# Hybrid decoder step: first projection blocks fed from token rows scaled before they are turned, residual read back in token order, mLSTM normalizer rows handled one weight block sooner

## What was changed

- x in token rows is multiplied by the token norm (VectorE tiles 0 and part of 1, ScalarE the rest of tile 1, GpSimd the 32 sample rows) before TensorE turns it. ScalarE then takes xnH straight from PSUM with the gain as its scale, VectorE xnL from PSUM with gain and subtraction. The copy to xT, the buffer y and the spread of the norm fall away.
- TensorE makes eight 256-column matmuls on constants first. It turns four chunks, then alternates: high halves of block 0 for chunk k, transposes of chunk k + 4. Block 1's high halves follow. Block 0's high half of the weights is made in four quarters.
- The squares and roots are made per tile, tile 1 in two halves. The 15 small loads of gains are issued by ScalarE's queue and not SyncE's.
- x goes to DRAM in token order as soon as it has landed. In the W_out stage four DMAs per chunk fetch it in 32 x 32 blocks, in pieces of 128 bytes, and VectorE turns the blocks.
- The normalizer rows are turned, copied and so ready for their store before the last gate block and not after it.

```diff
@@ -195,7 +195,8 @@
     table2_dram = nc.inline_tensor(table2, "turn_tables").ap()
-    xT_dram = nc.dram_tensor("xT_scratch", (P, KC, T), F32, kind="Internal").ap()
+    x_dram = nc.dram_tensor("x_scratch", (T, D), F32, kind="Internal").ap()
+    x_quads = x_dram.rearrange("(b i) d -> i b d", i=32)
     hb_dram = nc.dram_tensor("hb_scratch", (P, BH, S_P), F32, kind="Internal").ap()
...
@@ -491,7 +492,10 @@
             sqq = x_reg[:, BH * T:BH * T + 4 * T].rearrange("p (s t) -> p s t", s=4)
-            xT = xT_reg[:].rearrange("p (k t) -> p k t", k=KC)
+            x_s2_t = arena("x_s2_t", [P, D], 2 * XB + WB + 4 * KC * P)
+            x_rows = [xT_reg[:, 0:D], xT_reg[:, D:2 * D], x_s2_t[0:N_S, :]]
+            junk = KT[:].rearrange("p h s -> p (h s)")[:, D:2 * D]
+            XG = D // 4
             qr = xT_reg[:, HB * T:].rearrange("p (h t) -> p h t", h=HB)
...
@@ -562,15 +568,10 @@
                     sp.dma_start(x_tok[0:N_S, 2, :], A["x_sample"].rearrange("b s d -> (b s) d")).then_inc(x_in[2], 16)
-                    for t in range(2):
-                        sp.dma_start(x_tok[:, t, :], A["x_prompt"][0, t * P:(t + 1) * P]).then_inc(x_in[t], 16)
-                    sp.wait_ge(rows_zero, 1)
-                    for name, r0, nr in (("g_attn_norm", G_ATTN, 16), ("g_ffn_norm", G_FFN, 16), ("g_mlstm_out", G_ML, 16),
-                                         ("g_q_a", G_QA, 4), ("g_kv_a", G_KVA, 4), ("g_qk_nope_q", G_NQ, 1), ("g_qk_nope_k", G_NK, 1)):
-                        sp.dma_start(rows[r0:r0 + nr, :], A[name][0].rearrange("(c p) -> c p", p=P)).then_inc(rows_in, 16)
-                    for name, r in (("g_qk_rope_q", G_RQ), ("g_qk_rope_k", G_RK)):
-                        for h in range(4):
-                            sp.dma_start(rows[r:r + 1, 32 * h:32 * h + 32], A[name]).then_inc(rows_in, 16)
+                    sp.dma_start(x_tok[:, 0, :], A["x_prompt"][0, 0:P]).then_inc(x_in[0], 16)
+                    for h in range(2):
+                        half = slice(h * D // 2, (h + 1) * D // 2)
+                        sp.dma_start(x_tok[:, 1, half], A["x_prompt"][0, P:2 * P, half]).then_inc(x_in1[h], 16)
@@ -609,8 +610,10 @@
                     chunk(1)
-                    sp.wait_ge(x_cp, KC)
-                    sp.dma_start(xT_dram, xT).then_inc(xT_out, 16)
+                    for landed_ in (x_in[2], x_in[0], x_in1[0], x_in1[1]):
+                        sp.wait_ge(landed_, 16)
+                    sp.dma_start(x_dram[0:S_P].rearrange("(t p) d -> p t d", p=P), x_tok[:, 0:2, :]).then_inc(x_out, 16)
+                    sp.dma_start(x_dram[S_P:T], x_tok[0:N_S, 2, :]).then_inc(x_out, 16)
                     for i in range(2, 6):
@@ -654,36 +657,46 @@
                     pe.wait_ge(id_in, 16)
-                    for t in (2, 0, 1):
-                        pe.wait_ge(x_in[t], 16)
-
-                    def turn_x(c):
-                        need(pe, x_cp, c - 2)
-                        for t, (t0, n) in enumerate(TILES):
-                            tr = pe.transpose(bank[4 + c % 3][:, t0:t0 + n], x_tok[0:n, t, c * P:(c + 1) * P], ident[0:n, 0:n])
-                        tr.then_inc(x_t, 1)
-                    for c in range(3):
-                        turn_x(c)
+                    for _ in range(8):
+                        pe.matmul(bank[2][:, 0:2 * P], ident, cst[:, 0:2 * P], start=True, stop=True)
                     pe.wait_ge(rows_in, 16 * 15)
                     pe.transpose(bank[3][:, 0:60], rows[:], ident[0:60, 0:60]).then_inc(vec_t, 1)
-                    pe.wait_ge(x_rw, 1)
-                    for t, (t0, n) in enumerate(TILES):
-                        mm = pe.matmul(bank[7][:, t0:t0 + n], rw[0:n, t * P:(t + 1) * P], ident[0:n, 0:n], start=True, stop=True)
-                    mm.then_inc(x_rb, 1)
-                    for c in range(3, KC):
-                        turn_x(c)
-
-                    def half(n, k):
+
+                    def turn_x(c, tiles):
+                        if c % 4 == 0:
+                            g = c // 4
+                            for t in tiles:
+                                if t == 1:
+                                    pe.wait_ge(x_sc1a if g % 2 else x_sc1, g // 2 + 1)
+                                else:
+                                    pe.wait_ge(x_sc2 if t else x_sc0, g + 1)
+                        for t in tiles:
+                            t0, n = TILES[t]
+                            tr = pe.transpose(bank[4 + c % 4][:, t0:t0 + n], x_rows[t][0:n, c * P:(c + 1) * P], ident[0:n, 0:n])
+                        if 1 in tiles:
+                            tr.then_inc(x_t, 1)
+                    for c in range(4):
+                        turn_x(c, (0, 2))
+                    for c in range(4):
+                        turn_x(c, (1,))
+
+                    def high_half(n, k):
                         out_ = bank[n][:, 0:T]
...
                     for k in range(KC):
+                        if k == 12:
+                            pe.wait_ge(w_hi, 1)
+                        elif k % 4 == 0:
+                            pe.wait_ge(x_wh, k // 4 + 1)
                         pe.wait_ge(x_L, k + 1)
-                        for n in range(2):
-                            if k == 0:
-                                pe.wait_ge(w_hi, n + 1)
-                            half(n, k)
+                        high_half(0, k)
+                        if k + 4 < KC:
+                            turn_x(k + 4, (0, 2, 1))
+                    pe.wait_ge(w_hi, 2)
+                    for k in range(KC):
+                        high_half(1, k)
                     for n in range(2):
@@ -699,7 +712,6 @@
                         if n == 4:
-                            pe.wait_ge(x_re, 1)
                             latent_sums(0, bank[7])
@@ -751,7 +763,6 @@
                         return y[:, p % 2, :]
-                    pe.wait_ge(x_cp, KC)
                     pe.wait_ge(cst_in, 16)
@@ -961,34 +972,49 @@
                 def _(act):
+                    act.wait_ge(x_one, 1)
+                    act.activation(rc[:, 0:1], ssx[:, 5:6], ACT.Sqrt)
+                    act.wait_ge(rows_zero, 1)
+                    for name, r0, nr in (("g_attn_norm", G_ATTN, 16), ("g_ffn_norm", G_FFN, 16), ("g_mlstm_out", G_ML, 16),
+                                         ("g_q_a", G_QA, 4), ("g_kv_a", G_KVA, 4), ("g_qk_nope_q", G_NQ, 1), ("g_qk_nope_k", G_NK, 1)):
+                        act.dma_start(rows[r0:r0 + nr, :], A[name][0].rearrange("(c p) -> c p", p=P)).then_inc(rows_in, 16)
+                    for name, r in (("g_qk_rope_q", G_RQ), ("g_qk_rope_k", G_RK)):
+                        for h in range(4):
+                            act.dma_start(rows[r:r + 1, 32 * h:32 * h + 32], A[name]).then_inc(rows_in, 16)
                     act.wait_ge(id_in, 16)
-                    act.wait_ge(x_one, 1)
-                    junk = KT[:].rearrange("p (t h) s -> p t (h s)", t=2)
-                    for i, t in enumerate((2, 0, 1)):
-                        n = TILES[t][1]
-                        act.wait_ge(x_in[t], 16)
-                        need(act, x_ss, i - 1)
-                        act.activation(junk[0:n, i % 2], x_tok[0:n, t, :], ACT.Square, accum_out=ssx[0:n, t:t + 1]).then_inc(x_ss, 1)
+                    act.wait_ge(x_in[0], 16)
+                    act.activation(junk, x_tok[:, 0, :], ACT.Square, accum_out=ssx[:, 0:1]).then_inc(x_ss, 1)
+                    act.wait_ge(x_ss, 1)
+                    act.activation(ssx[:, 0:1], ssx[:, 0:1], ACT.Sqrt, scale=1.0 / D, bias=eps).then_inc(x_rt, 1)
+                    act.wait_ge(x_in1[0], 16)
+                    act.activation(junk[:, 0:D // 2], x_tok[:, 1, 0:D // 2], ACT.Square, accum_out=ssx[:, 1:2]).then_inc(x_ss, 1)
+                    act.wait_ge(x_s2, 1)
+                    act.activation(ssx[0:N_S, 2:3], ssx[0:N_S, 2:3], ACT.Sqrt, scale=1.0 / D, bias=eps[0:N_S]).then_inc(x_rt, 1)
+                    act.wait_ge(x_in1[1], 16)
+                    act.activation(junk[:, D // 2:], x_tok[:, 1, D // 2:], ACT.Square, accum_out=ssx[:, 3:4]).then_inc(x_ss, 1)
                     act.wait_ge(x_ss, 3)
-                    act.activation(ssx[:], ssx[:], ACT.Sqrt, scale=1.0 / D, bias=eps).then_inc(x_rt, 1)
-
-                    def copied(c):
+                    act.wait_ge(x_b1, 1)
+                    act.activation(ssx[:, 3:4], ssx[:, 3:4], ACT.Sqrt, scale=1.0 / D, bias=ssx[:, 4:5]).then_inc(x_rt, 1)
+                    act.wait_ge(x_rc, 3)
+                    for g in (1, 3):
+                        act.activation(x_rows[1][:, g * XG:(g + 1) * XG], x_tok[:, 1, g * XG:(g + 1) * XG], ACT.Copy, scale=ssx[:, 3:4]).then_inc(x_sc1a, 1)
+
+                    def first_high(g):
+                        if g == 0:
+                            act.wait_ge(w_landed[0], 16)
+                        part = slice(g * 4 * P, (g + 1) * 4 * P)
```

(118 more changed lines are left out.)

## What the kernel has to compute

```python
def rmsnorm(x, g):
    r = lax.rsqrt(jnp.mean(x * x, axis=-1, keepdims=True) + EPS)
    return x * r * g

def layer(x, ...):
    xn = rmsnorm(x, g_attn_norm)
    z = xn @ w_in            # 2048 -> mLSTM q,k,v,o,i,f, MLA latents, rotary key, two gates
    h_a, C, n, m = mlstm_branch(...)   # chunkwise, returns state matrix C and normalizer n
    h_b = attend(...)                  # MLA over paged latents
    merged = sigmoid(gate_a) * (h_a @ w_branch_a) + sigmoid(gate_b) * (h_b @ w_branch_b)
    x = x + merged @ w_out             # the residual x is added here
    f = conv_ffn(rmsnorm(x, g_ffn_norm), ...)
    return x + f, (c_kv, k_rope, C, n, m, conv_new)
```

## The kernel as it stood

| | |
|---|---|
| time, median of 3 runs | 2819.42 us (2818.06 to 2820.32) |
| the profiled execution's own time | 2820.87 us |
| its span | 2818.9 us |
| TensorE (PE) busy | 2757.3 us, 98% |
| VectorE (DVE) busy | 1622.2 us, 58% |
| ScalarE (ACT) busy | 1299.5 us, 46% |
| mean granted clock of TensorE | 0.995 |
| DMA | 393.54 MB, mean 140 GB/s |
| residual load of a chunk, issue to landing | median 5.5 us |

### Profiler output for the unedited kernel

The page is one execution under the profiler, slowest core; times in us unless marked ns, Lnnn a source line. Parts: engine busy times, 40 slices in busy tenths (PEclk is TensorE's granted clock), DMA queues, the critical chain, the costliest instruction groups (busy, mean ns, idle before and its releaser), DMA issues. The chain is left out here.

```text
span 2818.9 us, 54170 instructions
## 1 busy us (share of the span) xinstructions
PE 2757.3 (98%) x19290; PEld 2618.5 (93%) x19290; DVE 1622.2 (58%) x2705; ACT 1299.5 (46%) x2333; POOL 401.5 (14%) x762
## 2 busy tenths in 40 slices
PE   8999899999999999999999999999999999999999
PEld 7865799999999989999999999999999999999999
DVE  4565776665566653545554344445677744677644
ACT  5536665555556544444453333334444433444432
POOL 0102333433334310000000000012000000000000
PEclk9999999999999999999999999999999999999999
DMA  6623112222222166565656555556555456555464
GB/s 192 240 68 102 40 33 63 62 52 56 53 62 52 53 224 195 173 198 171 199 164 188 165 165 166 164 174 178 165 166 162 139 166 190 164 164 164 138 187 125
DMA packets 697428, 393.54 MB, mean 140 GB/s; under 512 B 65304, under 2 KB 679394, under 8 KB 696296
## 3 DMA queue, kind: packets, MB, share of 16 engines
q1 hardware_dynamic: 685032, 378.64, 45.9%
q10 hardware_dynamic: 11824, 11.50, 1.2%
q0 software_dynamic: 368, 0.81, 0.1%
HBM read 368.13 MB, written 22.75 MB: 139 GB/s over the span
## 5 line engine op out<-in xcount | busy, mean ns | idle before, releaser
L288 DVE TENSOR_TENSOR w_lo_b<-stage,w_hi_b 128x2048 fp32r<-128x2048 f32 (+1 forms) x289 | 619.1, 2142 | 409.8 <-ACT w_hi_b L281 409.6
L281 ACT ACTIVATE w_hi_b<-stage 128x2048 fp32r<-128x2048 f32 (+1 forms) x289 | 517.9, 1792 | 580.5 <-PE bank L305 537.5
L300 PE MATMUL bank<-xnH,w_hi_b 128*128 128x288 f32 x2752 | 747.0, 299 | 2.4 <-PEq L191 2.4
L301 PE MATMUL bank<-xnL,w_hi_b 128*128 128x288 f32 x2752 | 741.7, 296 | 0.0
L300 PEld LDWEIGHTS bank<-xnH,w_hi_b 128*128 128x128 f32 x2752 | 517.9, 188 | 12.1 <-issue 11.5
L301 PEld LDWEIGHTS bank<-xnL,w_hi_b 128*128 128x128 f32 x2752 | 517.7, 188 | 0.3
L1680 PE MATMUL bank<-uk_all,lat 128*128 128x384 f32 (+1 forms) x1344 | 444.8, 331 | 19.8 <-DVE lat L2466 5.8
L1682 PE MATMUL bank<-uk_all,lat 128*128 128x384 f32 (+1 forms) x1344 | 434.8, 323 | 0.0
L305 PE MATMUL bank<-xnH,w_lo_b 128*128 128x288 f32 x2752 | 391.9, 295 | 0.0
L305 PEld LDWEIGHTS bank<-xnH,w_lo_b 128*128 128x128 f32 x2752 | 373.8, 188 | 0.0
L1680 PEld LDWEIGHTS bank<-uk_all,lat 128*128 128x128 f32 x1344 | 253.5, 189 | 37.3 <-issue 23.0
(11 more groups left out here) (520 smaller groups left out, 3719.2 us busy)
## 6 DMA issues: line engine op xcount, KB each, us to landing
stage<-in_w_in_dram SPq DMA_DIRECT2D x88, 1024.0 KB, 5.2
stage<-in_w_up_dram SPq DMA_DIRECT2D x88, 1024.0 KB, 5.4
stage<-in_w_down_dram SPq DMA_DIRECT2D x64, 704.0 KB, 4.5
raw<-in_cache_kv_latent_dram SPq DMA_DIRECT2D x256, 64.0 KB, 1.8
stage<-in_w_branch_a_dram SPq DMA_DIRECT2D x16, 1024.0 KB, 5.6
stage<-in_w_branch_b_dram SPq DMA_DIRECT2D x16, 1024.0 KB, 5.4
stage<-in_w_out_dram SPq DMA_DIRECT2D x16, 1024.0 KB, 5.6
vals<-in_cache_kv_latent_dram SPq DMA_DIRECT2D x60, 256.0 KB, 2.9
```

What stands on the lines that cost most here:

```text
L281: act.activation(h, a, ACT.Copy).then_inc(w_hi, 1)
L288: dve.tensor_tensor(lo, a, h.bitcast(F32), ALU.subtract).then_inc(w_lo, 1)
L300: pe.matmul(out, hi, xH(k), start=first and k == 0, stop=False)
L301: pe.matmul(out, hi, xL(k), start=False, stop=False)
```

## On the chip

Run time went up by 1.6%.

| | before | after |
|---|---|---|
| time, median (lowest to highest), us | 2818.49 (2816.28 to 2820.32), 6 runs | 2862.25 (2859.11 to 2865.18), 6 runs |
| ratio to before, 95% interval | | 1.0158 (1.0147 to 1.0168) |
| span of the profiled execution, us | 2818.9 | 2862.9 |
| PE busy, share of the span | 2757.3 us, 98% | 2782.3 us, 97% |
| mean granted clock of TensorE | 0.995 | 0.983 |

A forecast was written before the change was run, and what follows sets the result against it. The prediction took TensorE, through its order, to bound the kernel at the start. From 2819.4 us it subtracted 5 us at the start and 1.3 us at the normalizer, giving 2813 us, range 2808 to 2818.

The forecast's parts named there:

- a transpose per chunk and 128-byte pieces should cost nothing: W_out stage: with VectorE about half busy and weights split a block ahead, the residual's new loading and turning add no time.
- The way to slower that was named: W_out stage: 128-byte residual pieces delay weight loads 0.5 us over 16 blocks, start gains only 1.5 us: 2825 us; slower 0.05.
- The start: Kernel's start: high halves of block 0 begin after four chunks, mixed with transposes; expected gain 5 us, halfway between two cases.
- slow rate throughout: Kernel's start: matmuls stay at 0.23 us each, so low halves end at 43 us, a gain of 1.5 us.
- full rate: Kernel's start: early matmuls or the mixture bring it; about 0.7 us per chunk, lows end at 36 us, gain 8.5 us.
- The first weight matmul: Kernel's start: block 0's high halves begin once four chunks are scaled, turned and split, at about 15 us.
- The normalizer: End of the mLSTM stage: moving transpose and store ahead of TensorE's last block saves about 1.3 us.

## Looking back

### Why the prediction was wrong

The forecast was 2813 us, a little faster; the measured time is 2862.3 us, 44 us slower than before.

**The main cause: "a transpose per chunk and 128-byte pieces should cost nothing" in the W_out stage. Wrong, by 47 us.** The argument was that VectorE is about half busy and weights are split a block ahead. Both are so, and neither is the point. The change put a wait for the residual load ahead of the split of weight block c + 1 in VectorE's order, while SyncE issues that load only after a weight load that waits for the split of block c. This makes a ring: 2.2 us of splitting, 0.4 us to issue the weight load, 6.0 us until the four residual DMAs have landed (up to 7.7 in other blocks), 0.5 us of turning: 9.2 us a block, 9.75 on the mean, where TensorE needs 6.4. VectorE stood waiting for these loads 104.3 us in all. In the kernel before, the load hung on the same split, but only the addition waited for it, a whole block later. With the turn moved behind the split, one line of VectorE's order, the kernel took 2816.3 us and the stage 117.3 us and not 163.4 (116.3 before). With the residual load issued ahead of the weight load, and VectorE's order left alone, it took 2815.4 us and the stage 116.2. Each edit opens the ring on one side and leaves pieces, bytes and DMAs as they were, and each gives back the stage's loss but for 1 us at most.

**The way to slower that was named had the wrong mechanism.** It was the small pieces holding up weight loads, 0.5 us a block, 2825 us. With one load a chunk in 1152-byte runs (as many bytes, but other elements of x) and the order kept, the kernel still took 2851.9 us and the stage 151.6: the pieces and the three further DMAs together are worth about 10 of the 44 us, and only because the ring puts their latency on the path. Outside of it they cost nothing that was seen. The Trainium skill, page "DMA: Bandwidth & Descriptors", section "Measured (HBM→SBUF, 128 partitions, SWDGE, issued from GpSimd)", says that "Transfers under 64 KB are descriptor-dominated", for DMAs issued from GpSimd. This case's traces, issued from SyncE, agree in direction and no further: in the ring four DMAs of 36 KB landed 5.8 to 7.7 us after the first issue and one of 144 KB 5.2 to 6.5 us after its own. What decided was who waited for them.

**The start: a gain of 5 us was forecast, 1.1 us were lost** (the low halves of blocks 0 and 1, the lows for short, ended at 45.5 us and not 44.4). The prediction had two cases, slow rate throughout (lows done at 43 us) and full rate (36 us), and took the middle, which neither case gives. The slow case came, later by 2.5 us: the pace of the mixed loop was 1.34 us a chunk, as its terms gave (3 x 0.297 + 2 x 0.23 = 1.35). The first weight matmul was placed at 15 us and came at 18.6: GpSimd's scaling of the sample rows held the first transpose until 14.3 us, and transposes and splits of four chunks followed. The eight early matmuls ended at 8.2 us, TensorE idled but for one small transpose, and the granted clock stood at 0.50 from 13 us on, until about 36.5 us. That the rate was the limit is shown by the run with 16 more matmuls that keep TensorE busy from the constants to the first split, but for 0.75 us: clock 1.00 throughout, 0.81 us a chunk, lows from 34.3 us and not 41.2, and 2807.1 us against 2816.3 us with the same W_out order. Without any early matmuls it took 2816.1 us. The prediction's full case had 0.7 us a chunk, a little too short. The Trainium skill, page "TensorE: Matmul & The Clock Gate", section "What's actually happening", says that "the default state is throttled, and activity releases the throttle". The trace of before agrees: its weight matmuls were 0.23 us apart from 29.0 to 34.2 us and 0.13 us apart behind that. What TensorE had done before differs from trace to trace: 7 us of transposes back to back, 22 to 29 us, had left those matmuls at the slow rate, and the run without early matmuls rose within the loop of two weight matmuls to three transposes, 13 us after its begin.

**The normalizer: turning its rows before the last gate block of the mLSTM stage was to save 1.3 us; 3.7 us came.** The mechanism was right and the term too small. The way to the next stage's first split fell by 2.2 us; and TensorE idled 1.6 us there and no longer 3.9, and kept the full rate, which saves 1.5 us in the next block. The prediction had no term for that. With the rows turned late again, on top of the turn behind the split, the same stretch took 18.96 us and not 14.48; the whole time rose by 2.6 us, within what the intervals leave open.

### What to carry to other kernels

When an instruction that waits for a DMA is put into a busy engine's order, follow the DMA's issue back: if its queue issues it behind another load that waits for that same engine's work, and the wait stands ahead of the work that lets the next load go, the two make a ring, and its period replaces the compute time however idle the engines look. Break the ring at its cheapest edge, by moving the wait behind the work that the queue waits for, or the load ahead of the one that waits. An earlier start of TensorE is worth only what its clock allows: here early matmuls that left 6 us idle behind them brought nothing, and those that reached to the real work, with no gap over 0.75 us, brought about 9 us.

### What the runs showed of the hardware that was not expected

- Sixteen extra 256-column matmuls at the start, whose results nobody reads, made the kernel 9 us faster (2816.3 to 2807.1 us), as the rate was kept; 6.9 us of that lie at the start.
- An idle time of 3.9 us of TensorE at a stage's end was followed by a block at half rate in part, worth 1.5 to 2.2 us, about as much as was idle beyond the other kernel; behind 1.6 us of idle time the clock stayed at 1.00.
- The PEclk column read 1.00 in the kernel before over matmuls 0.23 us apart, and in the run without early matmuls over a loop at 1.34 us a chunk; in the kernel after, the same pace stood under 0.50. At a kernel's start the pace of equal matmuls is the safer witness.
- VectorE turned a 128 x 288 float32 chunk in 32 x 32 blocks in 0.48 us; GpSimd took about 1.7 us for 32 x 512 elements multiplied by a scalar (6.82 us for four).
- SyncE's queue was occupied 3.3 to 4.1 us by four residual DMAs of 36 KB in 128-byte pieces where they were issued right behind a 1 MB weight load, and 1.8 us for most of them where they were issued ahead of it; by one of 144 KB in 1152-byte runs behind a weight load, 1.3 to 1.9 us as a rule.
